# Two tiles of an S5 scan interleaved on VectorE, with TensorE's state outputs one round later

## The diff under test

VectorE does the turning back of tile `d` and the turning of tile `d + 1` in turn, operation by operation, and then the scan of tile `d + 1`. The products of the turning back have a buffer of their own, `out_rot`, which lies on the second half of `x0_lo`, so the low halves of z for channels 4 to 7 are made behind the last tile and those for 0 to 3 between tiles. On TensorE `state_outputs(d - 1)` stand directly behind `chunk_inputs(d + 1)`. `prepare_k(d + 1)` closes the round of tile `d`; before, it made `d + 2`. The product of the skip with the identity leaves TensorE; GpSimd adds it to `k_t` in SBUF. ScalarE's order follows.

```diff
+            def add_skip(d):                       # GpSimd
+                pool.wait_ge(k_copied, d + 1)
+                pool.tensor_tensor(k_t[:, d, 0, :], k_t[:, d, 0, :], skip_eye[:, d, :], ALU.add)\
+                    .then_inc(skip_added, 1)
...
             for d in range(DT):                    # ScalarE
-                if d >= 1 and d + 2 < DT:
-                    mask_c(d + 2)
+                k_copy(d)
+                if d + 2 < DT:
+                    mask_w(d + 2)
+                if 3 <= d + 1 < DT:
+                    mask_c(d + 1)
                 if d + 2 < DT:
                     prep_copy(d + 2)
                 if d >= 1:
                     gelu(d - 1)
-                if d + 3 < DT:
-                    mask_w(d + 3)
-                if d + 2 < DT:
-                    k_copy(d + 2)
...
+            for k in range(2):                     # VectorE
+                turn_in(0, k)
+            for r in range(2):
+                join_in(0, r)
+            scan_chunks(0)
             for d in range(DT):
-                if d >= 1:
-                    dve.wait_ge(st_ready, 2 * d)
-                scan_tile(d)
-                if DT - 3 <= d < DT - 1:
-                    low_z(d - DT + 3)
-            for d in range(2, DT - 2):
-                low_z(d)
-            for n, b, j in SPLIT_IN_S5:
-                split(phases[n].unit0 + j + LEAD)
+                for k in range(2):
+                    if d + 1 < DT:
+                        turn_in(d + 1, k)
+                    turn_out(d, k)
+                for r in range(2):
+                    if d + 1 < DT:
+                        join_in(d + 1, r)
+                    join_out(d, r)
+                if d + 1 < DT:
+                    scan_chunks(d + 1)
+                if 3 <= d < DT - 1:
+                    low_z(d - 3)
+            dve.wait_ge(st_ready, 2 * DT)
+            low_z(DT - 4)
+            low_z(DT - 3)
+            split(phases[2].unit0 + LEAD)
             low_z(DT - 2)
             low_z(DT - 1)
+            split(phases[2].unit0 + 1 + LEAD)
...
                 pe.wait_ge(c_ready, 2 * (d + 1))   # TensorE, prepare_k
                 if d == 0:
-                    pe.wait_ge(skip_ready, 1)
-                if d < 2:
-                    pe.wait_ge(u_ready, 6 + 2 * d)
-                else:
-                    pe.wait_ge(prep_copied, 2 * d + 2)
+                    pe.wait_ge(u_ready, 6)
+                elif d + 1 < DT:
+                    pe.wait_ge(prep_copied, 2 * d + 4)
...
-                for g in range(PPT):
-                    rows = slice(32 * g, 32 * g + 32)
-                    last = mm(ps[rows, k_bank(d), 0:32], ident[rows, rows], skip_eye[rows, d, :],
-                              False, True)
...
             chunk_inputs(0)
             prepare_k(0)
-            prepare_k(1)
             for d in range(DT):
                 if d + 1 < DT:
                     chunk_inputs(d + 1)
+                if d:
+                    state_outputs(d - 1)
                 if d + 2 < DT:
                     prepare(d + 2)
                 direct_outputs(d)
-                if d == DT - 1:
-                    pe.wait_ge(v_read, DT)
-                    unit(phases[2], 0, 0)
-                    unit(phases[2], 0, 1)
-                state_outputs(d)
-                if d + 2 < DT:
-                    prepare_k(d + 2)
+                if d + 1 < DT:
+                    prepare_k(d + 1)
+            pe.wait_ge(v_read, DT)
+            unit(phases[2], 0, 0)
+            unit(phases[2], 0, 1)
+            state_outputs(DT - 1)
```

More of the change, by code:

```diff
@@ L203, in trunk @@
         x0_hi = sb("x0_hi", [P, DT, TOK], F32R)
+        with ExitStack() as area:
+            sb("gap_z", [P, DT // 2, TOK], F32, area)
+            out_rot = sb("out_rot", [P, 2, PPT, 2, CH], F32, area)
         x0_lo = sb("x0_lo", [P, DT, TOK], F32R)
@@ L378, in prep_bank @@
             return 2 * d if d < 2 else TA
-        def k_bank(d):
-            return TB if d == 1 else TA
         def left(p, b):
@@ L441, in trunk @@
         skip_ready = sem("skip_ready")
+        skip_added = sem("skip_added")
         c_copied = sem("c_copied")
@@ L446, in trunk @@
         dve_step = sem("dve_step")
+        turned_in = sem("turned_in")
+        in_ready = sem("in_ready")
+        scan_done = sem("scan_done")
+        turned_out = sem("turned_out")
         st_ready = sem("st_ready")
@@ L734, in _ @@
                     .then_inc(mix_rs, 1)
+            def add_skip(d):
+                pool.wait_ge(k_copied, d + 1)
+                pool.tensor_tensor(k_t[:, d, 0, :], k_t[:, d, 0, :], skip_eye[:, d, :], ALU.add)\
+                    .then_inc(skip_added, 1)
+            pool.wait_ge(skip_ready, 1)
+            add_skip(0)
             for d in range(DT - 2):
+                add_skip(d + 1)
                 pool.wait_ge(st_ready, 2 * (d + 1))
                 make_decay(d + 2)
+            add_skip(DT - 1)
             inverse_rms(2)
@@ L962, in k_copy @@
                 act.wait_ge(k_done, d + 1)
-                act.activation(k_t[:, d, :, :].rearrange("p s x -> p (s x)"), ps[:, k_bank(d), 0:P],
+                act.activation(k_t[:, d, :, :].rearrange("p s x -> p (s x)"), ps[:, TA, 0:P],
                                ACT.Copy).then_inc(k_copied, 1)
@@ L992, in _ @@
                 input_tile(d)
-            k_copy(0)
-            mask_w(2)
-            k_copy(1)
             for d in range(DT):
-                if d >= 1 and d + 2 < DT:
-                    mask_c(d + 2)
+                k_copy(d)
[3 more added lines that the diff above has]
+                    mask_c(d + 1)
                 if d + 2 < DT:
@@ L1335, in table, with chunk_sums @@
                 return t[:, PPT * d:PPT * d + PPT, :].unsqueeze(2).broadcast_to([P, PPT, 2, CH])
[L1337 to L1356, removed]
+            def chunk_sums(d):
+                return ps[:, 0:PPT, 0:2 * CH].rearrange("p g (r c) -> p g r c", r=2)
@@ new lines, in turn_in @@
+            def turn_in(d, k):
+                if k == 0:
+                    dve.wait_ge(v_done, d + 1)
+                    if d:
+                        dve.wait_ge(in_ready, 2 * d)
+                    dve.tensor_tensor(rot_a[:, :, :, :], chunk_sums(d), table(rotc, d), ALU.mult)\
+                       .then_inc(turned_in, 1)
+                else:
+                    dve.tensor_tensor(rot_b[:, :, :, :], chunk_sums(d), table(rots, d), ALU.mult)\
+                       .then_inc(v_read, 1)
@@ new lines, in join_in @@
+            def join_in(d, r):
+                if r == 0:
+                    dve.wait_ge(turned_in, d + 1)
+                    dve.wait_ge(v_read, d + 1)
+                    if d:
+                        dve.wait_ge(scan_done, d)
+                dve.tensor_tensor(rot_in[:, :, r, :], rot_a[:, :, r, :], rot_b[:, :, 1 - r, :],
+                                  ALU.add if r else ALU.subtract).then_inc(in_ready, 1)
+            def scan_chunks(d):
+                dve.wait_ge(in_ready, 2 * (d + 1))
@@ L1357, in scan_tile @@
                 dve.wait_ge(decay_ready, 2 if d == 0 else d + 3)
+                if d:
+                    dve.wait_ge(turned_out, 2 * d)
                 dve.tensor_tensor_scan(scan[:, :, :, :].rearrange("p g r c -> p (g r c)"),
@@ L1360, in scan_tile @@
                                        rot_in[:, :, :, :].rearrange("p g r c -> p (g r c)"),
[L1361 to L1373, removed]
+                                       0.0, ALU.mult, ALU.add).then_inc(scan_done, 1)
+            def turn_out(d, k):
+                if k == 0:
+                    dve.wait_ge(scan_done, d + 1)
+                    if d:
+                        dve.wait_ge(st_ready, 2 * d)
+                dve.tensor_tensor(out_rot[:, k, :, :, :], scan[:, :, :, :], table((rotc, rots)[k], d), ALU.mult)\
+                   .then_inc(turned_out, 1)
@@ L1375, in low_z @@
+            def join_out(d, r):
+                if r == 0:
+                    dve.wait_ge(turned_out, 2 * (d + 1))
+                    if d >= 2:
+                        dve.wait_ge(y_done, d - 1)
+                dve.tensor_tensor(states[:, d % 2, :, r, :], out_rot[:, 0, :, r, :],
+                                  out_rot[:, 1, :, 1 - r, :], ALU.subtract if r else ALU.add)\
+                   .then_inc(st_ready, 1)
             def low_z(d):
                 low_x(z_place(d), (x_hi[0], x_lo[0]), d)
-            for d in range(DT):
-                if d >= 1:
-                    dve.wait_ge(st_ready, 2 * d)
-                scan_tile(d)
-                if DT - 3 <= d < DT - 1:
-                    low_z(d - DT + 3)
@@ L1589, in prepare @@
                     pe.wait_ge(w_masked, 2 * (d - 1))
-                    pe.wait_ge(k_copied, d)
+                    pe.wait_ge(k_copied, d - 1)
+                    pe.wait_ge(u_ready, DT)
                 if d == 1:
@@ L1614, in prepare_k @@
                     for r in range(2):
```

(10 more changed lines are left out.)

## The computation

```
lr, li = mag*cos(ai*dt), mag*sin(ai*dt)            # one complex decay per state
bu = einsum('blgj,gpj->blgp', u, bb)                # inputs to 64 complex states of each of 64 groups
x[l] = lam * x[l-1] + bu[l]                         # associative_scan over the 256 positions
y = einsum('blgp,gjp->blgj', xr, c_re) - einsum('blgp,gjp->blgj', xi, c_im) + d_skip * u
z = gelu(y);  za, zb = split(z @ w_glu, 2);  h = h + za * sigmoid(zb)
```

## Baseline

| what | value |
|---|---|
| time, median of 3 | 951.66 us (951.27 to 951.83) |
| the profiled execution | 951.09 us, its span 949.4 us |
| busy over the whole span: PE, DVE, ACT, POOL | 99%, 65%, 53%, 18% |
| first VectorE operation of tiles 0, 1, 2, 3 starts at | 197.26, 202.83, 208.40, 213.97 us |
| end of the last tile's states | 242.21 us |
| TensorE: chunk sums of tiles 2 and 3 start at | 204.54 and 210.10 us |
| TensorE: skip product in `prepare_k` of tile 3 to the chunk sums behind it | 209.91 to 210.10 us |
| TensorE: state outputs of tile 6 / of tile 7 / third GLU unit start at | 236.63 / 245.59 / 246.61 us |

### Its profile

How to read it: one execution, slowest core, us unless ns; L and a number is a source line. 1 busy time by engine, 2 the same in 40 slices (tenths; PEclk the granted TensorE clock), 3 DMA queues, 4 the chain that set the end, 5 groups by cost and what they waited for, 6 DMA issues and landing times.

```text
span 949.4 us, 14880 instructions
## 1 busy us (share of the span) xinstructions
PE 938.7 (99%) x5809; PEld 778.1 (82%) x5809; DVE 617.1 (65%) x785; ACT 503.2 (53%) x715; POOL 172.1 (18%) x220
## 2 busy tenths in 40 slices
PE   9999999999999999999999999999999999999997
PEld 7888888888788888888888888888888888888886
DVE  5567967889766566655655666666567565666554
ACT  7654544576555554544653455455458554554441
POOL 4799999301000000000000000000060000000000
PEclk9999999999999999999999999999999999999999
DMA  9856666520456777777678677777761367777761
GB/s 342 286 176 199 178 189 185 178 70 4 126 189 195 212 212 205 220 192 246 210 187 254 176 225 213 214 211 241 220 179 44 113 197 216 215 216 204 186 218 45
DMA packets 137877, 180.11 MB, mean 190 GB/s; under 512 B 95184, under 2 KB 95952, under 8 KB 137808
## 3 DMA queue, kind: packets, MB, share of 16 engines
q1 hardware_dynamic: 137232, 178.33, 63.4%
q10 hardware_dynamic: 576, 0.84, 0.3%
HBM read 167.33 MB, written 1.05 MB: 177 GB/s over the span
## 4 chain that ended last, share of the span: by engine, by line
PE 93%; DVE 4%; issue 2%; ACT 1%; POOL 0%; POOLq 0%; DVEq 0%; ACTq 0%
PE ps L1450 91%; DVE scan L1358 1%; PE ps L1455 1%; DVE rot_b L1365 1%; DVE rot_a L1345 1%; PE ps L1479 1%; DVE rot_b L1347 1%; DVE rot_in L1354 0%; DVE states L1372 0%; ACT pr L1023 0%; PE ps L1669 0%; PE ps L1736 0%; DVE rot_a L1363 0%; PE ps L1598 0%; ACT L1023 0%
## 5 line engine op out<-in xcount | busy, mean ns | idle before, releaser
L1073 DVE TENSOR_TENSOR w_lo<-raw,w_hi 128x1024 fp32r<-128x1024 f32 x309 | 390.8, 1268 | 264.7 <-ACT w_hi L779 262.8
L779 ACT ACTIVATE w_hi<-raw 128x1024 fp32r<-128x1024 f32 x309 | 326.4, 1059 | 317.5 <-PE ps L1450 315.1
L1450 PE MATMUL ps<-w_hi,x_hi 128*128 128x512 f32 x896 | 351.1, 392 | 0.9 <-DVE x_lo L1087 0.8
L1450 PE MATMUL ps<-w_hi,x_lo 128*128 128x512 f32 x896 | 348.9, 389 | 0.0
L1450 PE MATMUL ps<-w_lo,x_hi 128*128 128x512 f32 x896 | 348.9, 389 | 0.0
L1450 PEld LDWEIGHTS ps<-w_hi,x_hi 128*128 128x128 f32 x896 | 168.3, 188 | 37.2 <-issue 2.2
L1450 PEld LDWEIGHTS ps<-w_hi,x_lo 128*128 128x128 f32 x896 | 168.4, 188 | 35.3
L1450 PEld LDWEIGHTS ps<-w_lo,x_hi 128*128 128x128 f32 x896 | 168.4, 188 | 34.0
L1450 PE MATMUL ps<-w_hi,hid_hi 128*128 128x512 f32 x352 | 137.1, 389 | 0.0
L1450 PE MATMUL ps<-w_lo,hid_hi 128*128 128x512 f32 x352 | 137.0, 389 | 0.0
L1450 PE MATMUL ps<-w_hi,hid_lo 128*128 128x512 f32 x352 | 137.0, 389 | 0.0
(11 more groups left out here) (163 smaller groups left out, 619.2 us busy)
## 6 DMA issues: line engine op xcount, KB each, us to landing
raw<-in_in SPq DMA_DIRECT2D x173, 512.0 KB, 4.5
raw<-in_out SPq DMA_DIRECT2D x88, 512.0 KB, 4.1
raw<-in_glu SPq DMA_DIRECT2D x16, 512.0 KB, 4.3
hid_lo<-prod SPq DMA_DIRECT2D x240, 32.0 KB, 2.7
raw<-in_k SPq DMA_DIRECT2D x8, 512.0 KB, 4.5
raw<-in_v SPq DMA_DIRECT2D x8, 512.0 KB, 4.5
raw<-in_q SPq DMA_DIRECT2D x8, 512.0 KB, 4.4
raw<-in_o SPq DMA_DIRECT2D x8, 512.0 KB, 4.3
```

Source lines behind the costliest of these rows:

```text
L779: act.activation(w_hi[:, gu % WS, :], raw[:, gu % RAW, :], ACT.Copy)\
L1073: dve.tensor_tensor(w_lo[:, gu % WS, :], raw[:, gu % RAW, :], w_hi[:, gu % WS, :].bitcast(F32), ALU.subtract)\
L1450: return pe.matmul(o, w, x, start=start, stop=stop, skip_group_check=True)
```

## On the chip

New time over old: 1.0013, so close to no change.

The changed kernel took 952.5 us in the median, the kernel before 951.45 us in the same set of runs: a ratio of 1.0013 (95% interval 1.0007 to 1.0019), which is about 1.2 us more. (The ratios are given as recorded and differ a little from the quotient of two medians.) On another chip the changed kernel took 952.55 us, with a ratio of 1.0012 (1.0003 to 1.0020).

What follows compares the result with a forecast made beforehand. TensorE was to become the limit in place of VectorE: 0.4 us lost up to tile 6's states, the GLU's 0.80 us wait gone, net gain 0.2 to 1.0 us. Forecast 950.9 us, range 949.4 to 952.2.

Steps and rivals of the forecast that it cites:

- VectorE pays for dependences, and interleaving covers them: VectorE, S5 part: free operations follow after 0.61 us, dependent ones 0.78; interleaved, a tile takes 5.0 us instead of 5.57.
- TensorE becomes the limit: S5 part: with VectorE at 5.0 us a tile, 5.3 with a low half, TensorE's round sets the pace.
- a round of 5.35 to 5.4 us: TensorE: 5.56 us before, 5.3 without the skip product (0.2), rather 5.35 to 5.4 as prepare's copy has less to hide behind.
- net gain of 0.2 to 1.0 us: Whole kernel: 0.4 us lost by the states of tile 6, the GLU's 0.80 us wait gone; the dense rest keeps the gain.
- 0.6 us lost to ScalarE's table load in the third round: ScalarE, third round: its table load of 1.28 us delays a copy by some 0.6 us.
- Gaps in TensorE's own stream, put at 0.5 to 1 us: TensorE, S5 part: gaps in its own stream, about 0.5 to 1 us in the trace, now count in full.
- States of tile 6 at 236.8 us, 0.4 later than before: End of the S5 part: states of tile 6 near 236.8 us against 236.4 before, 0.4 lost.
- The stall of 0.80 us in the GLU's first units goes away: GLU's first units: the wait of 0.80 us goes, since low halves of z come earlier.
- The rival that ScalarE runs late in every round: ScalarE, about 4.6 us of work a round, makes rounds 5.7 us, kernel 953.0; no own chance given, slower overall 0.08.

Runs made afterwards that it cites:

- with the wait filled: The changed kernel with five identity matmuls on TensorE between the chunk kernel of tile 0 and the chunk sums of tile 1: 953.07 us, ratio 1.0011.

## Review

### Why the prediction was wrong

**The main cause.** In the S5 part of the changed kernel TensorE sets the pace, and its round (from the chunk sums of one tile to those of the next) did not get shorter: 5.55 us, against 5.56 before. So VectorE's shorter tile became idle time in front of each tile. TensorE's new order then moved work from the head of the S5 part, where 1.3 us were won, to its end, where it met two waits and 2.0 us were lost. Two runs bear this out: with the eight skip products put back on TensorE the kernel took 953.74 us (1.0022 of the kernel before, against 1.0012 to 1.0013), about 1.2 us more; with prepare moved ahead of the state outputs, a round was 5.42 us and the kernel took 951.62 us (1.0005). Their intervals overlap with that of the changed kernel, so the weight lies on the trace. The chain of waits of the changed kernel, through one round and through the end (start, duration, what), shows who holds it:

```profile
203.33 3.63 PE ps L1485 x144
206.96 0.65 PE ps L1634 x16
207.60 1.22 PE ps L1485 x32
208.82 0.05 issue
...
236.05 2.20 PE ps L1485 x55
238.25 0.02 issue
238.27 0.29 ACT k_t L977
238.56 0.07 issue
238.63 1.53 POOL k_t L742
240.16 0.14 issue
240.30 11.82 PE ps L1485 x136
```

Through the rounds it is TensorE alone; before, it was VectorE there. At the end it passes through GpSimd's addition, which lets TensorE go on 0.25 us later than the wait for VectorE's states alone would have.

**VectorE pays for dependences, and interleaving covers them: right.** Steps follow at 0.60 instead of up to 0.78 us, scan to scan is 4.86 us where it isn't held up (estimate 5.0, 5.57 before). With VectorE put back to one tile after the other, and everything else as changed, the kernel took 954.08 us, 1.5 more. Waits for VectorE explain only 0.2 of that; most of it is longer gaps in TensorE's stream. So the interleaving is no loss, but what it is worth is not shown.

**TensorE becomes the limit: right; a round of 5.35 to 5.4 us: the step that failed.** The estimate took the skip product (0.2) off the round of before and added under 0.1 for the copy of prepare. Measured, the round is 5.55 us, because two costs were missed or put too low, 0.12 us each:

- The state outputs cost 1.02 us to the next piece and not 0.90. Before, the chunk kernel followed them, which uses the array in the same shape (128 rows by 32 columns); now prepare does, with 64 rows by 128 columns. In the kernel before, the state outputs of tiles 6 and 7, which a piece of another shape follows, took 1.02 too. The Trainium skill says in "TensorEngine Tiling (Array Packing)", Key Properties, that changing the tiling mode drains TensorE; this trace agrees, with 0.12 us.
- The copy of prepare holds the chunk kernel back by 0.12 us in every round, because only the direct outputs stand between prepare and the chunk kernel.

The next piece behind the state outputs before (start 208.42, so 0.90), and the copy of prepare after (it ends at 208.73; TensorE goes on at 208.88, as it goes on 0.14 us behind GpSimd's addition in the chain above):

```profile
209.32 0.66 PE L1450 MATMUL ps<-c_early,w_bd 128*32 128x128 f32 x16
...
207.65 1.08 ACT L971 ACTIVATE w_t<-ps 128x512 f32<-128x512 f32 x2 [2.08 <-PE ps L1634]
```

The round before held 5.48 us of TensorE's own work and 0.08 of waiting. 5.48 - 0.19 + 0.12 + 0.12 = 5.53, near the 5.55 read. Five rounds from the chunk sums of tile 2 to those of tile 7 took 29.1 us, gaps included, and 28.9 before: the middle of the S5 part gave nothing. The prediction had the last chunk sums end 2.4 us earlier than before (at 233 instead of 235.4); counted from the first chunk sums they ended 1.1 earlier. These 1.3 us turn its net gain of 0.2 to 1.0 us into about the loss of 0.9 that the S5 part shows.

**0.6 us lost to ScalarE's table load in the third round: hidden.** The copy that was to be late held the chunk kernel back no more than in other rounds. But a gap of 0.56 us in TensorE's stream had come just ahead of prepare, and ScalarE was busy until 213.70 us, when prepare had just ended (213.65). Without that gap the copy would have begun some 0.5 us late, so the estimate is not refuted; it can't be told from the gap.

**Gaps in TensorE's own stream, put at 0.5 to 1 us: too small.** These are stretches in which TensorE stands and no semaphore ends it. They add up to 1.7 us in the changed kernel's profile and to 1.3 in that of the kernel before; their cause is open.

**States of tile 6 at 236.8 us, 0.4 later than before: they were 1.9 later.** Counted from the first chunk sums, VectorE had them at 43.1 us after and at 41.2 before. The 3.8 us from the end of the last chunk sums to these states were sized nearly right (3.98); the chunk sums ended late, for the reasons above.

**The stall of 0.80 us in the GLU's first units goes away: right.** The two units ran without a stall and took 1.05 us less. The stretch from the last chunk sums on is longer all the same, by as much as the prediction's own terms give (from the end of the last chunk sums 2.8 us more than before to the states of tile 6, less 0.8 of stall, which is 2.0). From the start of the last chunk sums to the third GLU unit it took 13.1 us before and 15.1 after: the state outputs of tile 5 (1.3, with a gap of 0.27 in them) and the chunk kernel of tile 7 (0.6) now stand behind these chunk sums, TensorE waits 0.9 for the states of tile 6 and 0.25 around GpSimd's addition, and 1.05 is saved in the two units. 1.3 + 0.6 + 0.9 + 0.25 - 1.05 = 2.0. At the head the same deferral gave 1.3 back, less than it took, because the chunk kernel that used to fill TensorE's first wait left 0.9 us of waiting there. With the 0.2 of the middle, -1.3 + 0.2 + 2.0 = +0.9, the whole of what the S5 part is longer.

**The rival that ScalarE runs late in every round, with rounds of 5.7 us and 953.0 us in all,** named about the right size, but the wrong engine, so its number is luck. ScalarE stood idle ahead of the copy of prepare in most rounds; TensorE's own costs between pieces, its waits and its gaps made the rounds 5.8 us on average.

### What to carry to other kernels

When two engines take nearly the same time for a round (here 5.57 and 5.48 us), freeing one of them is worth at most the difference in each round, so add up the second engine's round piece by piece before counting on the first one's gain. Take its pieces in their new neighbourhood: what follows a piece changes its cost, and a copy that two pieces covered may not fit behind one. Delaying work by a round moves it from the head to the end; look at what it fills and what it waits for at both places.

### What the runs showed of the hardware

An addition of 128x32 on GpSimd takes 0.25 us or, beside VectorE, up to 1.52. Timelines of GpSimd and VectorE in the changed kernel, tile 0 and tile 7:

```profile
199.02 0.25 POOL L742 TENSOR_TENSOR k_t<-k_t,skip_eye 128x32 f32<-128x32 f32 x1 [4.91 <-ACT k_t L977]
...
238.63 1.52 POOL L742 TENSOR_TENSOR k_t<-k_t,skip_eye 128x32 f32<-128x32 f32 x1 [3.38 <-ACT k_t L977]
...
238.56 0.42 DVE L1393 TENSOR_TENSOR states<-out_rot 128x256 f32<-128x256 f32 x1
238.89 1.22 DVE L1375 TENSOR_TENSOR_SCAN scan<-decay_odd,rot_in 128x512 f32<-128x512 f32 x1
```

The late one ends at 240.15 us, just behind the scan. The other way round, a turning of VectorE with both inputs in SBUF took 1.13 instead of 0.69 us where GpSimd's decay began with it (with VectorE taking one tile after the other), while one that read PSUM took its 0.69 us beside the same decay before the change (208.40 and 208.45 us). The Trainium skill says in "SBUF — State Buffer", SBUF: two separate sides, that VectorE operations with two SBUF inputs and GpSimd operations that read SBUF exclude each other; these rows agree.

TensorE's stream has gaps that no semaphore ends, each 0.1 to 1.0 us, in these small matmuls. One profile each shows 1.3 us of them in the kernel before, 1.7 in the changed one, and 4.4 in the kernel before with GpSimd's skip. That spread is larger than the effect under study. They are not all chance: in each of the five later profiles with TensorE's new order the state outputs of tile 1 and of tile 3 hold a gap of 0.5 to 0.9 us, and in four of them those of tile 5 hold one of 0.3 to 1.0. In the same stretch a packet of 16 KB of code comes in every 3.3 to 4.5 us; whether that makes the gaps was not tried.

In the profile with prepare ahead of the state outputs, the granted clock stood at 0.50 (1.2 of 2.4 GHz) for over 3 us, some 2 us after TensorE's first wait of 0.90 us, which cost it about 1.5 us. Columns: stretch, length, busy time with instructions of PE, PEld, DVE, ACT and POOL, granted clock, DMA share, GB/s:

```profile
200.00:201.00 1.00, 1.00 (x35) 0.93 (x32) 0.91 (x2) 0.00 (x0) 0.00 (x0) 0.95 0.24 86
201.00:202.00 1.00, 1.00 (x14) 0.51 (x16) 1.00 (x3) 0.65 (x2) 0.00 (x0) 0.50 0.00 0
```

The changed kernel's profile has the same wait of 0.90 us and a granted clock of 1.00 behind it, so the wait alone does not bring the fall about. Of the 32 runs of the changed kernel behind its first one, five had a granted clock of 0.995 over the whole span and took 954.4 to 955.9 us; of the 51 runs of the kernel before whose clock is on record none was below 0.996, nor was any of the 11 with the wait filled below 0.998. That is too few to say whether the wait is at fault in these five.
